# The decay matrix of a chunked scan: subtraction and clamp in one GpSimd instruction per head, and no Relu pass on ScalarE

**Profiler page.** The page is one execution under the profiler, slowest core; times in us unless marked ns, Lnnn a source line. Parts: engine busy times, 40 slices in busy tenths (PEclk is TensorE's granted clock), DMA queues, the critical chain, the costliest instruction groups (busy, mean ns, idle before and its releaser), DMA issues.

```text
span 3682.5 us, 59770 instructions; the slowest of 8 cores (3653.3 to 3682.5 us)
## 1 busy us (share of the span) xinstructions
PE 3500.5 (95%) x22207; PEld 1758.2 (48%) x22207; DVE 1720.7 (47%) x3530; ACT 1496.8 (41%) x2638; POOL 815.4 (22%) x996
## 2 busy tenths in 40 slices
PE   5999999899999999999999999998999999999998
PEld 2544445544444445454445544455444444455443
DVE  3232226758575843323223222376676766432333
ACT  4221206656565653213213111266475757431232
POOL 1110111433434340101101001024252525200000
PEclk9999999999999999999999999999999999999999
DMA  8898996676665554878857758444858564545353
GB/s 155 149 138 151 143 153 151 167 225 216 205 217 184 173 130 114 136 108 133 138 85 118 134 115 142 85 143 127 251 183 240 184 195 144 126 92 90 53 128 85
DMA packets 139493, 543.83 MB, mean 148 GB/s; under 512 B 17712, under 2 KB 19408, under 8 KB 137168
## 3 DMA queue, kind: packets, MB, share of 16 engines
q0 software_dynamic: 54560, 230.81, 39.1%
q1 hardware_dynamic: 84656, 309.20, 25.8%
HBM read 717.43 MB, written 91.05 MB: 220 GB/s over the span
## 4 chain that ended last, share of the span: by engine, by line
PE 73%; ACT 8%; DVE 8%; DMA 6%; issue 4%; POOL 1%; DVEq 0%; SPq 0%; ACTq 0%; POOLq 0%
PE psum L514 73%; DMA ws<-ffn_w_gu 4%; ACT L511 1%; DVE n_tmp L502 1%; ACT E L511 1%; ACT Rb L511 1%; ACT n_tmp L511 1%; DVE E L502 1%; ACT psum L511 1%; ACT y_sq L511 1%; DMA wdq<-ffn_w_down 1%; POOL m L493 1%; DVE x L502 1%; DVE sT L493 0%; ACT P L511 0%
## 5 line engine op out<-in xcount | busy, mean ns | idle before, releaser
L514 PE MATMUL psum<-P,ws 128*128 128x512 bf16 x5120 | 1155.5, 383 | 47.1 <-DMA ws<-ffn_w_gu 14.7
L514 PE MATMUL psum<-Q,ws 128*128 128x512 bf16 x5120 | 1147.7, 382 | 34.5 <-DVE vT L493 11.8
L514 PEld LDWEIGHTS psum<-P,ws 128*128 128x128 bf16 x5120 | 493.1, 98 | 629.7 <-issue 82.1
L514 PEld LDWEIGHTS psum<-Q,ws 128*128 128x128 bf16 x5120 | 492.9, 98 | 609.8 <-issue 56.3
L493 DVE TENSOR_TENSOR hid<-f_sg,psum 128x512 bf16<-128x512 f32 (+1 forms) x440 | 267.4, 608 | 908.7 <-PE psum L514 861.8
L514 PE MATMUL psum<-hid,wdq 128*128 128x512 bf16 (+1 forms) x3520 | 651.1, 347 | 0.2 <-DMA wdq<-ffn_w_down 0.2
L511 ACT ACTIVATE f_sg<-psum 128x512 f32<-128x512 f32 (+1 forms) x440 | 233.3, 531 | 819.7 <-PE psum L514 819.2
L514 PEld LDWEIGHTS psum<-hid,wdq 128*128 128x128 bf16 x3520 | 313.8, 98 | 330.6 <-issue 0.8
L502 DVE SCALAR_TENSOR_TENSOR x<-psum,modT,x 128x512 f32<-128x512 f32 x192 | 144.0, 750 | 479.7 <-PE psum L514 479.7
L493 POOL TENSOR_TENSOR E<-t_ac,Rb 128x512 f32<-128x512 f32 x136 | 140.6, 1058 | 362.3 <-DVE t_de L493 340.5
L511 ACT ACTIVATE n_tmp<-x 128x512 f32<-128x512 f32 x216 | 133.6, 624 | 210.8 <-DVE x L502 177.4
(11 more groups left out here) (211 smaller groups left out, 3475.0 us busy)
## 6 DMA issues: line engine op xcount, KB each, us to landing
ws<-wscr SPq DMA_DIRECT2D x336, 512.0 KB, 4.7
ws<-ffn_w_gu POOLq DMA_DIRECT2D x176, 512.0 KB, 10.2
wdq<-ffn_w_down POOLq DMA_DIRECT2D x64, 704.0 KB, 8.4
ws<-w_ada POOLq DMA_DIRECT2D x72, 512.0 KB, 7.4
Rb<-ascr SPq DMA_DIRECT2D x64, 512.0 KB, 5.5
wscr<-w_in POOLq DMA_DIRECT2D x50, 512.0 KB, 13.7
xscr<-x SPq DMA_DIRECT2D x32, 512.0 KB, 7.8
x<-xscr SPq DMA_DIRECT2D x32, 512.0 KB, 7.2
```

Of the source, the lines that this page charges most:

```text
L514: self.put(self.e.matmul(out, lhsT=lhsT, rhs=rhs, start=start, stop=stop), name, key)
```

**Old kernel.**

| | before |
|---|---|
| time, median of 3 runs | 3684.05 us (3681.63 to 4047.47) |
| time of the profiled execution | 3684.19 us |
| its span, slowest core | 3682.5 us |
| TensorE (PE) busy | 3500.5 us, 95% |
| VectorE (DVE) busy | 1720.7 us, 47% |
| ScalarE (ACT) busy | 1496.8 us, 41% |
| GpSimd (POOL) busy | 815.4 us, 22% |
| share of PE in the chain that ended last | 73% |

**Reference program.**

```python
da = jnp.transpose(dtc * a.astype(f32).reshape(G, R), (0, 1, 3, 4, 2))  # a < 0, dt > 0
acum = jnp.cumsum(da, axis=-1)                       # falls along the chunk
seg = acum[..., :, None] - acum[..., None, :]
mask = jnp.tril(jnp.ones((T, T), dtype=bool))
decay = jnp.exp(jnp.where(mask, seg, -jnp.inf))
cb = jnp.einsum('bclgn,bcsgn->bcgls', c_, b_)
y_diag = jnp.einsum('bcgls,bcgrls,bcsgrp->bclgrp', cb, decay, xdt)
```

**Patch.** GpSimd computes the clamp together with the difference, as `min(Rb - t_ac, 0)`. The sign of the difference is turned, so ScalarE's exponential needs no scale of -1. The scalar operand is one column of `t_ac`, so there is one instruction for each head: eight of 128x128 in place of two of 128x512 for each half. The Relu pass and its signal are removed. Signals to the other engines stay after the last instruction of a half.

```diff
-                   ("act_step", ("dta", "dtb", "rs1", "ga1", "gaS1", "relu", "csi"))):
+                   ("act_step", ("dta", "dtb", "rs1", "ga1", "gaS1", "csi"))):
...
         def chunk_e(c, h):
             ac.wait_ge("seg", (c, 8 * h + 7))
-            ac.act(E_t[h][:], E_t[h][:], AF.Relu, "relu", (c, h))
-            ac.wait_ge("relu", (c, h))
-            ac.act(E_t[h][:], E_t[h][:], AF.Exp, "E", (c, h), scale=-1.0)
+            ac.act(E_t[h][:], E_t[h][:], AF.Exp, "E", (c, h))
...
             i = 4 if ci == SMP else ci
-            for g in (2 * half, 2 * half + 1):
-                o = 4 * (g % 2)
-                po.tt(E_t[half][:, o:o + 4, :], t_ac[:, i, 4 * g:4 * g + 4].unsqueeze(2).to_broadcast([128, 4, 128]), Rb[q][:, o:o + 4, :], ALU.subtract,
-                      *(("seg", (c, 4 * g + 3)) if g % 2 else (None, None)))
+            for o in range(8):
+                h = 8 * half + o
+                po.ts(E_t[half][:, o, :], Rb[q][:, o, :], t_ac[:, i, h:h + 1], ALU.subtract, *(("seg", (c, h)) if o == 7 else (None, None)), s2=0.0, op1=ALU.min)
```

**After the run.** New time over old: 1.007, so slower.

The changed kernel takes 3709.4 us (median of four executions) against 3684.1 us: 1.007 of the time before, with a 95% interval of 1.005 to 1.009. That is 25 us slower, within 2%. The prediction was 3681 us with a range of 3660 to 3712: the time is inside the range, but it moved the other way, and by more than the measurement is uncertain.

A forecast was written before the change was run, and what follows sets the result against it. The prediction took TensorE to bound the mixers. From 3684 us it subtracted 5 us for ScalarE reaching later work earlier and added 2 us for Cp and sT coming later: 3681 us, range 3660 to 3712.

The forecast's parts named there:

- TensorE is the bound: In the mixers: TensorE busy 385.0 of 400 and 394.0 of 410 us, leaving about 31 us for other engines to give back.
- ScalarE's pass is worth little: On ScalarE: 68 of 136 passes over E go, 72 us of its time, but only 5 us of the kernel's saved.
- the price of an instruction on GpSimd: Eight 128x128 instructions a half: 3.4 us at 0.427 us each, or 2.4 us at about 0.3 us; 2.1 us before.
- the slack: Between GpSimd's difference and ScalarE's start on it: a six-microsecond gap in the timeline, absorbing a microsecond more on GpSimd.
- the term for a late `Cp`: In the sum: 2 us lost where Cp and sT come later.
- the foretold excess: On GpSimd: 0.3 to 1.3 us more for each of 68 halves, 20 to 90 us in all.
- the foretold 3.4 us a half: On GpSimd: eight instructions a half at the 0.427 us of its two-input 128x128 instruction.
- The rival: On GpSimd: tensor_scalar at 1.06 us, a half 8.5 us, 60 chunks overrun, about 3850 us; chance 0.10 of over 2% slower.

**Why the prediction was wrong.**

**What happened.** The main cause of the 25 us is the last chunk of a tile of the mixer. There GpSimd adds squares for the next norm between the two halves of the decay matrix and in front of `Cp`, for which TensorE waits next. The eight new instructions of a half take 5.5 us in place of 2.1 us; the two halves' 7.0 us more used up 4.3 us of idle time and made `Cp` 2.7 us later. With the change made in that chunk alone, 8 chunks of 34, and every value as in the reference, the kernel was slower by a factor of 1.0088 (1.0072 to 1.0104), all of the loss and more; with it made in the other 26 alone, two executions took 1.002 to 1.004 of the time before. TensorE's waits for `Cp` rose from 4.2 to 14.2 us. A quarter to a half of the loss is TensorE's clock, which falls towards its lower level right behind such a wait: the mean granted clock went from 0.9929 to 0.9890, and on the slowest core TensorE was busy 7.6 us longer with the same matmuls. Two smaller parts, 5.4 us more of waiting for `p_sg` at the start of the first mixer and 3.3 us more for `Btok`, come with the change of the other chunks: they are there when those 26 alone are changed (13.6 and 8.9 us) and all but gone with the last chunks alone (8.2 and 6.2 us, against 8.2 and 5.6 us before).

**Right: TensorE is the bound, and ScalarE's pass is worth little.** 5 us were foretold for taking 72 us off ScalarE. With the Relu pass gone alone the kernel was at 0.9977 of the time, 8 us faster.

**Wrong in size: the price of an instruction on GpSimd.** The prediction took 0.3 us for one-input work on 128 columns, from a copy of 48 columns in 0.230 us, and 0.43 us as an upper bound from a bf16 tensor_tensor of 128x128. It is 0.71 us: 0.28 us of start-up and 3.34 ns a column (1.993 us at 512 columns), where the broadcast tensor_tensor that it replaced takes 1.058 us for 512 columns. One operation alone takes 0.60 us. So GpSimd gained 237 us instead of 20 to 90 us, and a half became 3.5 us longer instead of 0.3 to 1.3 us. The Trainium skill, "GPSIMD Engine Reference", section 4.1 "Engine selection", puts two-input elementwise work on GpSimd at about half of VectorE's speed and one-input work at roughly line-rate. No row here compares the two engines on this work, but on GpSimd itself the order is the other way, and the measurement decides: the one-input tensor_scalar of two operations takes nearly twice the time of the two-input instruction at the same 512 columns.

**The step that failed: the slack, and with it the term for a late `Cp`.** From a gap of six microseconds between GpSimd's difference and ScalarE's pass in one chunk, the prediction took it that a microsecond more on GpSimd is absorbed, and it put 2 us into its sum for `Cp` and the state coming later. That term measured 10.0 us of waits for `Cp` alone, and the clock's part on top. The chunk that was read is a middle one: both halves stand together (4.02 us of GpSimd), no additions of squares lie between them, and nothing is due soon. In the last chunk the idle times were 2.38 and 3.71 us, in two pieces ahead of the additions, for two halves together. Even so the slack was larger than the foretold excess: with one operation in place of two, 4.7 us a half, 2.6 us more than before, the kernel was at 0.9987 (0.9960 to 1.0015). So it took both, the mis-sized price and the slack of the wrong chunk, to turn the sign; the foretold 3.4 us a half lies where the time does not rise yet: two instructions of 512 columns, 4.0 us a half, gave 0.9974 (both of these runs with other decay values).

**The rival named the right engine and the wrong law.** The prediction's way to the other side had each instruction at 1.06 us, 60 chunks overrunning their slots, and 3850 us. The kernel has 34 chunks, 68 halves, so 60 is a miscount, and 3850 us does not follow from 12.8 us for each. The instruction cost two thirds of the rival's price, and the larger part of the loss came from one place of each tile and not from a share in every chunk.

**What to carry to other kernels.**

A helper engine's slack is that of its tightest place: before giving it work, look in its timeline for the stretch where other duties of the same engine stand between the new work and what the bounding engine waits for next, and compare the added time with the idle time there. When an instruction form has no row, take its price from measurement; neither a copy of 48 columns nor a bf16 tensor_tensor of the same width bounded a tensor_scalar. When TensorE bounds a kernel, look at the granted clock behind a wait too: in the two cases looked at here it cost about as much again as the wait, while other waits of like length cost nothing.

**What the runs showed of the hardware that was not expected.**

- On GpSimd a tensor_scalar in f32 with its first scalar from a column takes 0.711 us at 128 columns and 1.993 us at 512 with subtract and minimum, and 0.602 us at 128 columns with subtract alone. A tensor_tensor of 512 columns in f32, one input broadcast, takes 1.058 us. The one-input form has the higher price per column: 3.34 ns, against at most 2.07 ns (1.058 us over 512 columns).
- An idle time of TensorE of 1.67 us, with one of 0.70 us a microsecond later, was followed by 3.4 us at the lower clock level, and one of 2.67 us by 6 us at it. In the kernel before, where the wait there is 0.7 us, the clock stayed at 1.00; it also stayed at 1.00 behind single waits of 1.88 and 1.71 us elsewhere.
- A VectorE scalar_tensor_tensor of 128x128 f32, 0.34 us in the kernel before, took 7.16 us in the changed kernel and ended as GpSimd's unbroken run of work ended (691.0 and 690.9 us). That the one held up the other is inferred from the times.
- An engine that is 55% busy can be what holds up one that is 95% busy, at six places of a few microseconds in a span of 3,700.
